# The second feed-forward product as seven block products

## The chip, the cores and the metric

The kernel runs on one core of a Trainium2 chip. The metric is the device time of one execution, in microseconds. TensorE multiplies, VectorE and ScalarE do the elementwise work, GpSimd a few small operations, and SyncE issues most of the DMA transfers between the chip's memory and the on-chip buffers. The engines run side by side and wait for each other on semaphores.

## The reference, cut to what matters

An encoder layer for two sequences of 1024 and 512 tokens, 1536 together, in float32. What matters here is its last part, the feed-forward block:

```python
hid = jnp.square(jax.nn.relu(rms_norm(x, ln2_pre_g) @ w_ff_in))   # (1536,1024) @ (1024,4096)
x = x + rms_norm(hid @ w_ff_out, ln2_post_g)                      # (1536,4096) @ (4096,1024)
```

## The kernel before

The program is a row of stages: `project`, `prepare`, `attend`, `deltanet`, `merge`, `mix_out`, `ff_in`, `ff_out`. Only the last two are touched. Each stage ends with a barrier of all engines, and what a stage leaves goes through scratch tensors in the chip's memory.

Every product is made in split precision. An operand is cast by ScalarE to the short float that TensorE multiplies (`hi`), VectorE subtracts that from the operand (`lo`), and three matmuls stand for one: hi x hi, hi x lo and lo x hi.

`ff_in` makes the first product as seven block products in place of eight (the scheme of Strassen and Winograd). Both operands are halved in both directions; sums of the blocks are multiplied, and sums of the seven results are the four blocks of the output. Tokens are taken in two halves of 768, and each half goes through 16 steps `j` (`NJ`) of 256 output columns, so 32 steps. A step has seven products `q` of 12 matmuls of 384 columns each. TensorE puts them into four PSUM banks A to D, two sets of which alternate. In step `j` VectorE first makes the four weight sums of step `j + 1` (`weight_sums`, lines 2458 to 2465), and then, beside product `q`, the low part of weight block `q` of step `j + 1` (`weight_lo`, line 2446) and the sums of results: `part`, `both`, `mixed`, then the four blocks of the output in `stage` (`c22`, `c11`, `c21`, `c12`; lines 2511 to 2532). ScalarE keeps the first product (`kept`), casts the weights of step `j + 1` and, at the end of a step, cuts the outputs at zero and squares them, each in two instructions of 768 columns (`squares`). TensorE's product 5, the sixth, waits for `both`, since it takes its bank over.

SyncE's queue is in order. In step `j` it loads the weights of step `j + 2` into one of two buffers `w_raw` (line 2333) and then stores the step's output, `stage`, to `hid_s` (line 2355), after ScalarE's squares; then comes step `j + 1`. VectorE's `weight_sums` waits for the load, `c22` for the store two steps back. The load is 1024 pieces of 1 KB, the store 768 of 1 KB. Two transfers of `project` serve as measures below: the load of its weights, 1024 pieces of 1 KB too (line 262), and the write of a tile of 128 turned tokens to `ht_s`, 1024 pieces of 512 B (line 299).

`ff_out` makes the second product plainly. Each half of the 1024 output columns is one pass: its weights, 32 blocks of the contraction of 512 columns, stay in SBUF as `w2_hi` and `w2_lo`, and 12 tiles of 128 tokens go by, 96 matmuls of 512 columns each. Weights and hidden tiles come through a ring of four buffers of 512 KB, are cast by ScalarE (lines 2726, 2735) and split by VectorE (2765, 2771). At the start of a pass the weights come part by part, and the first two tiles are multiplied as they arrive. The first pass's results go to a scratch tensor and come back in the second, where ScalarE sums the squares, GpSimd makes the reciprocal root, and VectorE scales and adds the residual.

Of the kernel before, what the change touches and what calls it, by code (L numbers as in the profile page):

```python
# [117 lines left out]
def uses(u, t, per):  # L118

    return (t + (2 - u)) * (per // 2)  # L120
# [2117 lines left out]
def ff_in(nc, io):  # L2238
# [19 lines left out]
    X_OF = [X11, T1, T2, X12, X21, X11, X22]  # L2258
    X_SUM = {1: "t1", 2: "t2", 3: "t3", 5: "t4"}
# [3 lines left out]
    with ExitStack() as ctx:  # L2263
# [8 lines left out]
        stage = c.sb("ff_stage", [P, 2, 2 * TB, 2, P])  # L2272
# [8 lines left out]
                 "c21_done", "c22_done", "c12_done", "row1_cut", "row0_cut", "row1_done", "row0_done")  # L2281
# [42 lines left out]
        with nc.Block("ff_in") as block:  # L2324
            @block.sync
            def _(sp):
# [61 lines left out]
            def _(act):  # L2388
# [20 lines left out]
                def squares(u, j):  # L2409
# [3 lines left out]
                    act.activation(stage[:, u, :, 1], stage[:, u, :, 1], ACT.Relu).then_inc(s["row1_cut"], 1)  # L2413
                    act.wait_ge(s["c11_done"], j + 1)
                    act.wait_ge(s["c12_done"], j + 1)
                    act.activation(stage[:, u, :, 0], stage[:, u, :, 0], ACT.Relu).then_inc(s["row0_cut"], 1)
                    act.wait_ge(s["row1_cut"], j + 1)
                    act.activation(stage[:, u, :, 1], stage[:, u, :, 1], ACT.Square).then_inc(s["row1_done"], 1)
                    act.wait_ge(s["row0_cut"], j + 1)
                    act.activation(stage[:, u, :, 0], stage[:, u, :, 0], ACT.Square).then_inc(s["row0_done"], 1)  # L2420
# [5 lines left out]
                def step(u, j, half):  # L2426
                    for q in range(Q):
                        if q == 0:

                            act.wait_ge(s["product"], j * Q + 1)  # L2430
                            if not known(j, 0):
                                act.wait_ge(s["c11_done"], j)
# [10 lines left out]
            def _(dve):  # L2443
# [43 lines left out]

                weight_sums(0, 0)
# [11 lines left out]
                def step(u, j, half):  # L2500
# [4 lines left out]
                    for q in range(Q):  # L2505
                        if q == 2:
                            dve.wait_ge(s["product"], count(j, 2))
                            if not known(j, 0):
                                dve.wait_ge(s["p1_p6_p5"], j)
                            dve.wait_ge(s["p1_kept"], j + 1)  # L2510
                            dve.tensor_tensor(part[:], kept[:], bank(u, BANK_B), ALU.add).then_inc(s["p1_p6"], 1)
                        if q == 3:
                            dve.wait_ge(s["product"], count(j, 3))
                            dve.wait_ge(s["p1_p6"], j + 1)
                            if not known(j, 0):
                                dve.wait_ge(s["c12_done"], j)
                            dve.tensor_tensor(both[:], part[:], bank(u, BANK_C), ALU.add).then_inc(s["p1_p6_p7"], 1)
                            dve.tensor_tensor(mixed[:], part[:], bank(u, BANK_D), ALU.add).then_inc(s["p1_p6_p5"], 1)
# [3 lines left out]
                            dve.tensor_tensor(stage[:, u, TB:2 * TB, 1], tiles(both[:]), tiles(bank(u, BANK_D)), ALU.add).then_inc(s["c22_done"], 1)  # L2522
                        if q == 4:
                            dve.wait_ge(s["product"], count(j, 4))
                            dve.tensor_tensor(stage[:, u, 0:TB, 0], tiles(kept[:]), tiles(late_bank(u, j, BANK_A)), ALU.add).then_inc(s["c11_done"], 1)
                        if q == 5:
                            dve.wait_ge(s["product"], count(j, 5))
                            dve.tensor_tensor(stage[:, u, 0:TB, 1], tiles(both[:]), tiles(late_bank(u, j, BANK_C)), ALU.add).then_inc(s["c21_done"], 1)
                        if q == 6:
                            dve.wait_ge(s["product"], count(j, 6))  # L2530
                            dve.wait_ge(s["p1_p6_p5"], j + 1)
                            dve.tensor_tensor(stage[:, u, TB:2 * TB, 0], tiles(mixed[:]), tiles(late_bank(u, j, BANK_D)), ALU.add).then_inc(s["c12_done"], 1)
# [17 lines left out]
                steps(dve, step)  # L2550
    end_phase(nc, c)


def ff_out(nc, io):

    KF = DFF // P
    HC = D // 2
    UNIT = 1024
    RING = 4
    WK, HK = UNIT // HC, UNIT // P
    PARTS = KF // WK
    UNITS = PARTS + 4 * NT
    MID = PARTS // 2


    w_parts = [("w", n) for n in range(PARTS)]
    h_chunks = [("h", n) for n in range(4)]
    OPENING = (h_chunks[0:1] + w_parts[:MID] + h_chunks[1:3] + w_parts[MID:] + h_chunks[3:],
               w_parts[:MID] + h_chunks[0:1] + w_parts[MID:] + h_chunks[1:])

    ARRIVED = []
    for order in OPENING:
        sizes = [1 if kind == "w" else 2 for kind, _ in order]
        ARRIVED.append({item: sum(sizes[:n + 1]) for n, item in enumerate(order)})
    with ExitStack() as ctx:  # L2580
        c = Core(nc, ctx, "ff_out")
        whi = c.sb("w2_hi", [P, KF, HC], F32R)
        wlo = c.sb("w2_lo", [P, KF, HC], F32R)
        raw = c.sb("ff_raw", [P, RING, UNIT])
        hhi = c.sb("hid_hi", [P, 2, KF // 2, P], F32R)
        hlo = c.sb("hid_lo", [P, 2, KF // 2, P], F32R)
        y0 = c.sb("y_half", [P, 2, HC])
        h = c.sb("h_in", [P, 2, D])
        out = c.sb("y_out", [P, D])
        gain = c.sb("gain_g", [P, D])  # L2590
        stat = c.sb("stat_g", [P, 2, 4])
        mhalf = c.sb("mhalf_g", [P, 1])

        acc = c.ps("y_ps", [P, 4, 512])
        junk = c.ps("squares_g", [P, 2, HC])
        raw_in = [c.sem(f"raw_in{n}") for n in range(RING)]
        y_stored, h_in = c.sems2("y_stored"), c.sems2("h_in")
        names = ("const_in", "mhalf_done", "passed", "hi_done", "lo_done", "products", "w_passed", "squared", "sum_done", "ms_done",
                 "rstd_done", "acc_used", "normed", "added", "out_stored")
        s = {n: c.sem(n) for n in names}  # L2600

        def opens(t):
            return isinstance(t, int) and t < 2

        def bank(u, t):
            return 2 + t if opens(t) else u

        def ring(eng, w_unit, h_unit, done):

            def opening(half):
                for kind, n in OPENING[half]:
                    first = half * UNITS + ARRIVED[half][kind, n] - (1 if kind == "w" else 2)
                    if kind == "w":
                        w_unit(half, n, first)
                        if half and n == PARTS - 1:
                            done(0, 1, NT - 1)
                    else:
                        for part in range(2):  # L2620
                            h_unit(half, n % 2, n // 2, part, n, (first + part) % RING, first + part)

            def hidden(half, t):
                for kh in range(2):
                    for part in range(2):
                        r = 2 * kh + part
                        h_unit(half, t, kh, part, t * 2 + kh, r, t * 4 + (half * UNITS + PARTS + r))
            for half in range(2):
                opening(half)
                hidden(half, 2)  # L2630
                done(half, 0, 0)
                done(half, 1, 1)
                with eng.Fori(1, NT // 2 - 1) as i:
                    for u in range(2):
                        hidden(half, i * 2 + (u + 1))
                        done(half, u, i * 2 + u)
                hidden(half, NT - 1)
                done(half, 0, NT - 2)
            done(1, 1, NT - 1)

        with nc.Block("ff_out") as block:
            @block.sync
            def _(sp):
                def load_part(half, n, unit):

                    sp.wait_ge(s["lo_done"], unit + 1)
                    sp.dma_start(raw[:, unit % RING].rearrange("p (k j) -> p k j", k=WK),
                                 io["w_ff_out"].rearrange("(k p) n -> p k n", p=P)[:, WK * n:WK * (n + 1), half * HC:(half + 1) * HC]).then_inc(raw_in[unit % RING], 16)

                def load_hidden(half, t, kh, part, chunk, r, unit):  # L2650
                    sp.wait_ge(s["lo_done"], unit + 1)
                    k0 = kh * KF // 2 + part * HK
                    sp.dma_start(raw[:, r].rearrange("p (k j) -> p k j", j=P),  # L2653
# [200 lines left out]
```

## Time and profile before

| | |
|---|---|
| median of the runs shown (3, 2911.95 to 2913.34) | 2913.2 us |
| the profiled execution's own time | 2924.54 us |
| its span, first to last instruction | 2922.5 us |
| mean granted TensorE clock | 0.929 |
| TensorE busy | 2589.8 us, 89% |
| VectorE busy | 1797.8 us, 62% |
| ScalarE busy | 1294.7 us, 44% |
| DMA | 373.68 MB, mean 128 GB/s |

The profile is of one execution, so differences between rows go with 2924.54 and not with the median. Matmuls overlap and their ends are modelled: what one costs is read from the starts of many. A granted clock of 1.00 is 2.4 GHz.

### The profile page before, as it was taken

How to read it: one execution, taken by the hardware profiler on the slowest of the kernel's cores; microseconds unless marked ns; L12 is line 12 of the kernel's file. 1: busy time of each engine (PE TensorE's matmuls, PEld its weight loads, DVE VectorE, ACT ScalarE, POOL GpSimd, SP SyncE). 2: the span in 40 equal slices, each digit the busy share in tenths (PEclk: the TensorE clock that was granted, in tenths of full speed). 3: DMA queues.
4: the chain of work that ended last, by engine and by line, in shares of the span. 5: the costliest groups of instructions: out<-in, count | busy, mean ns of one | idle time of the engine just before them, and what ended most of it. 6: DMA issues, size and time to landing. Idle time of an engine off the chain costs nothing. (4 is left out here: it accounts for less than half of the span.)

```text
span 2922.5 us, 40598 instructions
## 1 busy us (share of the span) xinstructions
PE 2589.8 (89%) x14236; PEld 2344.8 (80%) x14236; DVE 1797.8 (62%) x3494; ACT 1294.7 (44%) x2461; POOL 321.9 (11%) x358
## 2 busy tenths in 40 slices
PE   5999999985689977999868889499999969998998
PEld 4999989985567767888856768499999958887887
DVE  6689879966678877666534433577887742224333
ACT  4464434534578854653424033345555542223221
POOL 0110000006600012111103223000000000000000
PEclk7999999997789987897889989799999989999999
DMA  3443533328400023223135654354444364346443
GB/s 120 136 151 132 170 99 119 127 97 226 153 3 12 12 82 109 104 77 110 73 134 188 184 208 167 130 169 126 126 126 126 111 213 130 101 133 208 169 152 104
DMA packets 272664, 373.68 MB, mean 128 GB/s; under 512 B 29376, under 2 KB 213568, under 8 KB 267520
## 3 DMA queue, kind: packets, MB, share of 16 engines
q1 hardware_dynamic: 235504, 339.22, 35.8%
q10 hardware_dynamic: 37008, 32.48, 3.3%
q8 instruction: 90, 1.47, 0.2%
q14 instruction: 62, 0.51, 0.1%
HBM read 262.04 MB, written 108.82 MB: 127 GB/s over the span
## 5 line engine op out<-in xcount | busy, mean ns | idle before, releaser
L389 PE MATMUL proj_ps<-x_hi,win_hi 128*128 128x384 f32 x1064 | 363.1, 341 | 37.5 <-DVE win_lo L573 22.3
L389 PE MATMUL proj_ps<-x_lo,win_hi 128*128 128x384 f32 x1064 | 360.3, 339 | 0.0
L389 PE MATMUL proj_ps<-x_hi,win_lo 128*128 128x384 f32 x1064 | 360.1, 338 | 0.0
L2383 PE MATMUL ff_ps<-ffx_hi,w_hi 128*128 128x384 f32 x896 | 303.1, 338 | 33.9 <-DVE w_lo L2446 28.6
L2681 PE MATMUL y_ps<-w_hi,hid_hi 128*128 128x512 f32 x768 | 301.7, 393 | 31.0 <-DVE w_lo L2765 21.3
L2771 DVE TENSOR_TENSOR hid_lo<-ff_raw,hid_hi 128x1024 fp32r<-128x1024 f32 x96 | 113.9, 1223 | 328.3 <-ACT hid_hi L2735 328.2
L2383 PE MATMUL ff_ps<-ffx_lo,w_hi 128*128 128x384 f32 x896 | 302.1, 337 | 0.0
L2383 PE MATMUL ff_ps<-ffx_hi,w_lo 128*128 128x384 f32 x896 | 301.9, 337 | 0.0
L2681 PE MATMUL y_ps<-w_lo,hid_hi 128*128 128x512 f32 x768 | 300.5, 391 | 0.0
L2681 PE MATMUL y_ps<-w_hi,hid_lo 128*128 128x512 f32 x768 | 300.3, 391 | 0.0
L2735 ACT ACTIVATE hid_hi<-ff_raw 128x1024 fp32r<-128x1024 f32 x96 | 97.3, 1053 | 359.9 <-PE y_ps L2681 330.7
L389 PEld LDWEIGHTS proj_ps<-x_hi,win_hi 128*128 128x128 f32 x1064 | 203.3, 191 | 41.7 <-DVE x_lo L577 22.8
L389 PEld LDWEIGHTS proj_ps<-x_lo,win_hi 128*128 128x128 f32 x1064 | 203.5, 191 | 0.0
L389 PEld LDWEIGHTS proj_ps<-x_hi,win_lo 128*128 128x128 f32 x1064 | 203.3, 191 | 0.0
L2383 PEld LDWEIGHTS ff_ps<-ffx_hi,w_hi 128*128 128x128 f32 x896 | 170.6, 190 | 36.4 <-DVE ffx_lo L2450 29.3
L2681 PEld LDWEIGHTS y_ps<-w_hi,hid_hi 128*128 128x128 f32 x768 | 145.2, 189 | 64.8 <-DVE w_lo L2765 23.2
L2383 PEld LDWEIGHTS ff_ps<-ffx_lo,w_hi 128*128 128x128 f32 x896 | 170.4, 190 | 0.0
L2383 PEld LDWEIGHTS ff_ps<-ffx_hi,w_lo 128*128 128x128 f32 x896 | 170.3, 190 | 0.0
L2681 PEld LDWEIGHTS y_ps<-w_hi,hid_lo 128*128 128x128 f32 x768 | 145.2, 189 | 30.5
L2681 PEld LDWEIGHTS y_ps<-w_lo,hid_hi 128*128 128x128 f32 x768 | 145.3, 189 | 29.8
L460 ACT ACTIVATE win_hi<-win_raw 128x512 fp32r<-128x512 f32 x152 | 95.4, 630 | 110.3 <-PE proj_ps L389 110.2
L2398 ACT ACTIVATE w_hi<-w_sums 128x512 fp32r<-128x512 f32 x128 | 80.2, 629 | 127.3 <-PE ff_ps L2383 118.1
(291 smaller groups left out, 5425.1 us busy)
## 6 DMA issues: line engine op xcount, KB each, us to landing
ff_raw<-s_hid_s SPq DMA_DIRECT2D x96, 512.0 KB, 5.0
win_raw<-in_w_in SPq DMA_DIRECT2D x38, 1024.0 KB, 5.2
w_raw<-in_w_ff_in SPq DMA_DIRECT2D x32, 1024.0 KB, 7.2
pack_in<-s_dn_s SPq DMA_DIRECT2D x24, 1024.0 KB, 7.3
s_hid_s<-ff_stage SPq DMA_DIRECT2D x32, 768.0 KB, 4.4
ff_raw<-in_w_ff_out SPq DMA_DIRECT2D x32, 512.0 KB, 4.8
s_gate_s<-proj_stage SPq DMA_DIRECT2D x32, 384.0 KB, 6.0
s_dn_s<-dn_pack SPq DMA_DIRECT2D x12, 1024.0 KB, 5.1
```

What stands on the lines that cost most here:

```text
L389: mm = pe.matmul(out, w[:, q, k], x[:, q, k], start=k == 0 and first == 0, stop=k == KH - 1 and first == 2)
L460: act.activation(whi[:, q], source(j % 2, q), ACT.Copy).then_inc(s["w_hi"], 1)
L2383: mm = pe.matmul(out, w[:, q, k], x[:, q, k], start=k == 0 and first == 0, stop=k == KH - 1 and first == 2)
L2398: act.activation(whi[:, q], source(u, q), ACT.Copy).then_inc(s["w_hi"], 1)
L2681: mm = pe.matmul(acc[:, bank(u, t)], x[:, (t if opens(t) else kh), k], y[:, w], start=w == 0 and first == 0, stop=w == KF - 1 and first == 2)
L2735: act.activation(hhi[:, t if opens(t) else kh, part * HK:(part + 1) * HK].rearrange("p k j -> p (k j)"), raw[:, r], ACT.Copy).then_inc(s[" ...
L2771: dve.tensor_tensor(hlo[:, b, ks].rearrange("p k j -> p (k j)"), raw[:, r], f32(hhi[:, b, ks]).rearrange("p k j -> p (k j)"), ALU.subtract ...
```

## The change

`ff_out` is rewritten as seven block products too. The contraction is cut into even and odd blocks of 128, the output columns into two halves, the tokens into six pairs of tiles (`m`). For each of seven weight blocks or sums of blocks `q`, all six pairs go by: 42 products of 48 matmuls. One weight block lies in `w2_hi` and `w2_lo`; during the last pair of a block (`LATE`) each eighth of it (a unit) is replaced by the next block's as soon as TensorE has passed it. VectorE makes the weight sums in place (`weight_sum`) from loaded parts and adds the products up in `y_acc`, which holds the whole output.

The sums of the hidden operand are made in `ff_in`: VectorE adds four sums of 384 columns to `stage` (`hidden_sums`), in the next step, ahead of its second `weight_lo`, and the store waits for them and writes seven blocks of three tiles to a new scratch tensor `hq_s`, one piece of 128 floats for each partition, block and tile. In exchange TensorE adds products 4 to 6 onto what lies in their banks, so that VectorE's `mixed` goes, except in the first step, and `c11` becomes one ScalarE cut from PSUM.

The core of the diff (the rest of `ff_out` is replaced whole; of it stand here the constants, SyncE's order, TensorE's loop and VectorE's part):

```diff
-        stage = c.sb("ff_stage", [P, 2, 2 * TB, 2, P])
+        stage = c.sb("ff_stage", [P, 2, 8, TB, P])
...
-                    sp.wait_ge(s["row0_done"], j + 1)
-                    sp.wait_ge(s["row1_done"], j + 1)
+                    sp.wait_ge(s["h_sum"], j * 4 + 4)
                     f = j - NJ * half
-                    t0 = 2 * TB * half
-                    sp.dma_start(io["hid_s"][t0:t0 + 2 * TB, :, bass.ds(f * 2, 2), :].rearrange("t p a j -> p t (a j)"),
-                                 stage[:, u].rearrange("p t a j -> p t (a j)")).then_inc(stored[u], 16)
+                    sp.dma_start(io["hq_s"][half][:, :, :, bass.ds(f, 1), :].rearrange("o m p a j -> p (o m) (a j)"),
+                                 stage[:, u, H11:HS4 + 1].rearrange("p o m j -> p (o m) j")).then_inc(stored[u], 16)
...
+                        fresh = q < 4 or known(j, 0)
...
-                                mm = pe.matmul(out, w[:, q, k], x[:, q, k], start=k == 0 and first == 0, stop=k == KH - 1 and first == 2)
+                                mm = pe.matmul(out, w[:, q, k], x[:, q, k], start=fresh and k == 0 and first == 0, stop=k == KH - 1 and first == 2,
+                                               skip_group_check=not fresh)
...
+                        if q == 4 and not known(j, 0):
+                            act.wait_ge(s["product"], count(j, 4))
+                            act.wait_ge(s["c22_done"], j + 1)
+                            act.activation(stage[:, u, H11], tiles(bank(u, BANK_A)), ACT.Relu).then_inc(s["c11_done"], 1)
...
+                def hidden_sums(u, j):
+
+                    dve.wait_ge(s["row1_done"], j + 1)
+                    dve.wait_ge(s["row0_done"], j + 1)
+                    dve.tensor_tensor(stage[:, u, HS1], stage[:, u, H21], stage[:, u, H22], ALU.add).then_inc(s["h_sum"], 1)
+                    dve.tensor_tensor(stage[:, u, HS3], stage[:, u, H11], stage[:, u, H21], ALU.subtract).then_inc(s["h_sum"], 1)
+                    dve.wait_ge(s["h_sum"], j * 4 + 1)
+                    dve.tensor_tensor(stage[:, u, HS2], stage[:, u, HS1], stage[:, u, H11], ALU.subtract).then_inc(s["h_sum"], 1)
+                    dve.wait_ge(s["h_sum"], j * 4 + 3)
+                    dve.tensor_tensor(stage[:, u, HS4], stage[:, u, H12], stage[:, u, HS2], ALU.subtract).then_inc(s["h_sum"], 1)
+
+                def mixed_at(q):
+                    return q == 1
...
+                        if mixed_at(q) and not known(j, 0):
+                            hidden_sums(1 - u, j - 1)
...
+    KP = DFF // (2 * P)
+    NM = NT // 2
+    NQ = 7
+    NP = NQ * NM
+    UNITS = 8
+    KU = KP // UNITS
+    HALVES = 2
+    KH = KP // HALVES
+    HRING = 3
+    PARTS = 4
+    BANKS = 6
+    P1, P5, P6, P4, P7, P3, P2 = range(NQ)
+    LOADED = {P1: B11, P7: B22, P3: B22, P2: B21}
+    ADDED = {P5: B12, P6: B22, P4: B21, P7: B12}
+    LATE = NM - 1
...
+                load_hidden(0)
+                load_weights(P1, 0)
+                load_weights(P1, 1)
+                load_hidden(1)
+                load_weights(P1, 2)
+                load_weights(P1, 3)
+                load_hidden(2)
                 sp.dma_start(gain[:], io["ln2_post_g"][0].partition_broadcast(P)).then_inc(s["const_in"], 16)
+                for n in range(NP):
+                    q, m = where(n)
+                    for x in (2 * n + 3, 2 * n + 4):
+                        if x < HALVES * NP:
+                            load_hidden(x)
+                    if q + 1 < NQ and m < PARTS:
+                        load_weights(q + 1, m)
...
+                    for i in range(UNITS):
+                        if i % 4 == 0:
+                            pe.wait_ge(s["h_lo"], 2 * n + i // 4 + 1)
+                        if m == 0:
+                            pe.wait_ge(s["w_lo"], UNITS * q + i + 1)
+                        x = (2 * n + i // 4) % HRING
+                        for k in range(i * KU, (i + 1) * KU):
+                            for first, (a, b) in enumerate(((hhi, whi), (hhi, wlo), (hlo, whi))):
+                                mm = pe.matmul(bank(n), a[:, x, k % KH], b[:, k], start=k == 0 and first == 0, stop=k == KP - 1 and first == 2)
...
+                for n in range(NP):
+                    q, m = where(n)
+                    if n + 1 < NP:
+                        hidden_lo(2 * n + 2)
+                    if m != LATE and n:
+                        combine(n - 1)
+                    if m == LATE and q + 1 < NQ:
+                        for i in range(4):
+                            weight_lo(q + 1, i)
+                    if q + 1 in ADDED and 1 <= m <= PARTS:
+                        weight_sum(q + 1, m - 1)
+                    if n + 1 < NP:
+                        hidden_lo(2 * n + 3)
+                    if m == LATE and q + 1 < NQ:
+                        for i in range(4, UNITS):
+                            weight_lo(q + 1, i)
+                    if m == LATE:
+                        combine(n - 1)
+                    if q == P3:
+                        finish(m)
+                    elif q == P2 and m:
+                        finish(NM + m - 1)
```

## Rows read from the trace of the kernel before

**Rows 1.** The page: busy time of each engine; the chain that ended last, by engine.

```profile
PE 2589.8 (89%) x14236; PEld 2344.8 (80%) x14236; DVE 1797.8 (62%) x3494; ACT 1294.7 (44%) x2461; POOL 321.9 (11%) x358
...
PE 16%; DMA 2%; DVE 1%; ACT 0%; issue 0%; SPq 0%; POOL 0%; POOLq 0%; DVEq 0%; ACTq 0%
```

**Rows 2.** Stretches: length, busy us of each engine, granted clock, DMA share, GB/s.

```profile
1960.00:2010.00 50.00, 50.00 (x290) 50.00 (x290) 37.09 (x62) 25.55 (x42) 0.00 (x0) 1.00 0.46 140
...
2110.00:2160.00 50.00, 47.22 (x269) 46.29 (x268) 46.12 (x69) 30.28 (x44) 0.00 (x0) 1.00 0.42 130
...
2353.00:2372.00 19.00, 0.44 (x3) 0.12 (x1) 3.87 (x4) 6.28 (x7) 0.10 (x1) 0.65 0.55 195
2372.00:2412.00 40.00, 35.78 (x145) 28.04 (x146) 26.00 (x22) 21.73 (x22) 0.00 (x0) 0.95 0.88 283
2412.00:2515.00 103.00, 103.00 (x455) 85.23 (x455) 23.61 (x20) 22.85 (x26) 0.00 (x0) 1.00 0.37 117
...
2619.00:2660.00 41.00, 32.98 (x144) 26.36 (x142) 26.64 (x22) 23.96 (x24) 0.00 (x0) 0.95 0.78 264
```

**Rows 3.** The chain that ended last, in order of time: start, us, what.

```profile
2411.74 207.07 PE y_ps L2681 x912
...
2660.19 253.26 PE y_ps L2681 x1104
2913.45 0.02 issue
```

**Rows 4.** Timeline of one `ff_in` step, VectorE and ScalarE: start, us, instruction.

```profile
2000.40 0.55 DVE L2532 TENSOR_TENSOR ff_stage<-ff_mixed,ff_ps 128x384 f32<-128x384 f32 x1 [0.72 <-PE ff_ps L2383]
...
2001.68 0.69 DVE L2458 TENSOR_TENSOR w_sums<-w_raw 128x512 f32<-128x512 f32 x1
...
2002.28 0.68 DVE L2459 TENSOR_TENSOR w_sums<-w_raw 128x512 f32<-128x512 f32 x1
...
2002.88 0.69 DVE L2461 TENSOR_TENSOR w_sums<-w_sums,w_raw 128x512 f32<-128x512 f32 x1
...
2003.15 0.83 ACT L2420 ACTIVATE ff_stage<-ff_stage 128x768 f32<-128x768 f32 x1
...
2003.70 0.69 DVE L2465 TENSOR_TENSOR w_sums<-w_raw,w_sums 128x512 f32<-128x512 f32 x1
...
2008.72 0.55 DVE L2517 TENSOR_TENSOR ff_both<-ff_part,ff_ps 128x384 f32<-128x384 f32 x1 [0.72 <-PE ff_ps L2383]
...
2009.20 0.55 DVE L2518 TENSOR_TENSOR ff_mixed<-ff_part,ff_ps 128x384 f32<-128x384 f32 x1
...
2014.96 0.56 DVE L2532 TENSOR_TENSOR ff_stage<-ff_mixed,ff_ps 128x384 f32<-128x384 f32 x1 [0.72 <-PE ff_ps L2383]
```

**Rows 5.** Timeline of SyncE's queue in that step: the store, then the load.

```profile
2004.15 0.39 SPq L2355 DMA_DIRECT2D s_hid_s<-ff_stage  x1
2005.09 0.38 SPq L2333 DMA_DIRECT2D w_raw<-in_w_ff_in  x1
```

**Rows 6.** DMA from 2000 to 2014.55: GB/s in 40 slices; the load's us to landing.

```profile
GB/s 0 0 0 0 0 0 0 0 0 0 0 0 0 17 329 349 338 355 253 262 206 282 341 276 228 256 363 388 374 341 87 0 0 0 0 0 0 0 0 0
...
w_raw<-in_w_ff_in SPq DMA_DIRECT2D x1, 1024.0 KB, 6.5
```

**Rows 7.** DMA from 200 to 208, in `project`: first a lone write, then a lone load.

```profile
GB/s 15 0 0 0 0 0 131 307 292 289 289 289 289 287 294 154 0 0 0 0 0 0 0 0 0 0 46 143 184 317 266 353 369 384 384 389 394 379 384 379
...
win_raw<-in_w_in SPq DMA_DIRECT2D x1, 1024.0 KB, 4.8
s_ht_s<-x_tok SPq DMA_DIRECT2D x1, 512.0 KB, 3.2
```

**Rows 8.** Timeline: SyncE's first issue in `ff_out`.

```profile
2361.20 0.36 SPq L2666 DMA_DIRECT2D gain_g<-in_ln_post_g  x1
```

**Rows 9.** The page's costliest groups: the split of hidden tiles in `ff_out`.

```profile
L2771 DVE TENSOR_TENSOR hid_lo<-ff_raw,hid_hi 128x1024 fp32r<-128x1024 f32 x96 | 113.9, 1223 | 328.3 <-ACT hid_hi L2735 328.2
...
L2735 ACT ACTIVATE hid_hi<-ff_raw 128x1024 fp32r<-128x1024 f32 x96 | 97.3, 1053 | 359.9 <-PE y_ps L2681 330.7
```

More of the change, by code:

```diff
@@ L2576, in ff_out @@
[L2576 to L2579, printed above, removed]
+    NQ = 7
[6 more added lines that the diff above has]
+    PARTS = 4
+    KPART = KP // PARTS
+    BANKS = 6
+    H11, H12, H22, HS1, HS2, HS3, HS4 = range(7)
+    P1, P5, P6, P4, P7, P3, P2 = range(NQ)
+    OPERAND = {P1: H11, P5: HS1, P6: HS2, P4: H22, P7: HS3, P3: HS4, P2: H12}
@@ L2586, in ff_out @@
[L2586 to L2589, printed above, removed]
+        whi = c.sb("w2_hi", [P, KP, HC], F32R)
+        wlo = c.sb("w2_lo", [P, KP, HC], F32R)
+        wraw = c.sb("w2_raw", [P, KP, HC])
+        part = c.sb("w2_part", [P, 2, KPART, HC])
+        y = c.sb("y_acc", [P, NM, 2, D])
+        hraw = c.sb("hid_raw", [P, HRING, KH, P])
+        hhi = c.sb("hid_hi", [P, HRING, KH, P], F32R)
@@ L2590, in ff_out @@
+        hlo = c.sb("hid_lo", [P, HRING, KH, P], F32R)
         gain = c.sb("gain_g", [P, D])
-        stat = c.sb("stat_g", [P, 2, 4])
+        stat = c.sb("stat_g", [P, NTILES, 3])
         mhalf = c.sb("mhalf_g", [P, 1])
[L2594 to L2599, printed above, removed]
@@ L2600, in ff_out @@
-        s = {n: c.sem(n) for n in names}
[L2602 to L2639, printed above, removed]
@@ new lines, in ff_out @@
+        acc = c.ps("y_ps", [P, BANKS, 512])
+        junk = c.ps("squares_g", [P, D])
+        h = part.rearrange("p a k n -> p (a k n)").rearrange("p (r d) -> p r d", d=D)
+        h_in = [c.sem(f"h_in{n}") for n in range(HRING)]
+        w_in = [c.sem(f"w_in{n}") for n in range(PARTS)]
+        part_in = c.sems2("part_in")
+        res_in = [c.sem(f"res_in{n}") for n in range(4)]
+        names = ("const_in", "mhalf_done", "h_hi", "h_lo", "w_hi", "w_lo", "w_sum", "half", "passed", "act_read", "dve_read", "u2_done",
+                 "squared", "ms_done", "rstd_done", "normed", "added", "y_stored")
@@ new lines, in ff_out, with where, bank, quarter @@
+        s = {n: c.sem(n) for n in names}
+        w2 = io["w_ff_out"].rearrange("(k two p) n -> two p k n", two=2, p=P)
+        def where(n):
+            return n // NM, n % NM
+        def bank(n):
+            return acc[:, n % BANKS]
+        def quarter(m, i, k):
+            return y[:, m, i, k * HC:(k + 1) * HC]
+        def sums_to(q, i):
+            return PARTS * sorted(ADDED).index(q) + i + 1
+        def loads_to(q):
+            return 16 * (sorted(LOADED).index(q) + 1)
+        def tile_of(idx):
+            m, i = idx % NM, 1 - idx // NM
+            return m, i, m // 3 * 6 + 3 * i + m % 3
@@ L2643, in _ @@
             def _(sp):
[L2644 to L2653, printed above, removed]
-                                 io["hid_s"][bass.ds(t, 1)].rearrange("a p k j -> p (a k) j")[:, k0:k0 + HK, :]).then_inc(raw_in[r], 16)
@@ L2669, in _ @@
+                for idx in range(NTILES - 2, NTILES):
+                    store(idx)
+                sp.wait_ge(s["y_stored"], 16 * NTILES)
             @block.tensor
             def _(pe):
-                pe.sem_inc(s["products"], 2)
-                def products(u, t, kh, parts=None, passed=False):
-                    for n in range(kh * MID, (kh + 1) * MID):
-                        if parts:
-                            pe.wait_ge(s["lo_done"], parts[n] + RING)
-                        for w in range(WK * n, WK * (n + 1)):
-                            k = w - kh * KF // 2
-                            for first, (x, y) in enumerate(((hhi, whi), (hhi, wlo), (hlo, whi))):
-                                mm = pe.matmul(acc[:, bank(u, t)], x[:, (t if opens(t) else kh), k], y[:, w], start=w == 0 and first == 0,
-                                               stop=w == KF - 1 and first == 2)
-                        if passed:
-                            mm.then_inc(s["w_passed"], 1)
-                    if passed:
-                        pe.wait_ge(s["w_passed"], (kh + 1) * MID)
-                        pe.sem_inc(s["products"], 1)
-                    else:
-                        mm.then_inc(s["products"], 1)
@@ new lines, in take, with square @@
+                def take(n):
+                    q, m = where(n)
+                    if q > P5:
+                        return
+                    act.wait_ge(s["half"], 2 * n + 2)
+                    if q == P1:
+                        act.activation(y[:, m, 0].rearrange("p (k n) -> p k n", k=2), along(bank(n), 1, 2), ACT.Copy).then_inc(s["act_read"], 1)
+                    else:
+                        act.activation(quarter(m, 1, 1), bank(n), ACT.Copy).then_inc(s["act_read"], 1)
+                def square(idx):
+                    m, i, t = tile_of(idx)
+                    act.wait_ge(s["dve_read"], (P7 if i else P2) * NM - NM + m + 1)
+                    if idx:
+                        act.wait_ge(s["squared"], idx)
+                    act.activation(junk[:], y[:, m, i], ACT.Square, accum_out=stat[:, idx, 0:1]).then_inc(s["squared"], 1)
@@ new lines, in _ @@
+                hidden_hi(0)
+                for i in range(UNITS):
+                    weight_hi(P1, i)
+                    if i == 3:
+                        hidden_hi(1)
+                for n in range(NP):
+                    q, m = where(n)
+                    if m != LATE and n:
+                        take(n - 1)
+                    if n + 1 < NP:
+                        hidden_hi(2 * n + 2)
+                    if m == LATE and q + 1 < NQ:
+                        for i in range(4):
+                            weight_hi(q + 1, i)
+                    if n + 1 < NP:
+                        hidden_hi(2 * n + 3)
+                    if m == LATE and q + 1 < NQ:
+                        for i in range(4, UNITS):
+                            weight_hi(q + 1, i)
+                    if m == LATE:
+                        take(n - 1)
+                    if q == P3:
+                        square(m)
+                    elif q == P2 and m:
+                        square(NM + m - 1)
@@ new lines, in weight_sum @@
+                def weight_sum(q, i):
+                    nth = sums_to(q, i) - 1
+                    dve.wait_ge(part_in[nth % 2], 16 * (nth // 2 + 1))
+                    if q in LOADED:
+                        dve.wait_ge(w_in[i], loads_to(q))
+                    else:
+                        dve.wait_ge(s["w_lo"], UNITS * (q - 1) + 2 * i + 2)
+                    r, p = wraw[:, i * KPART:(i + 1) * KPART].rearrange("p k n -> p (k n)"), part[:, nth % 2].rearrange("p k n -> p (k n)")
+                    a, b = (p, r) if q in (P5, P6) else (r, p)
+                    dve.tensor_tensor(r, a, b, ALU.subtract).then_inc(s["w_sum"], 1)
@@ new lines, in combine @@
+                def combine(n):
+                    q, m = where(n)
+                    if q == P1:
+                        return
+                    c11, c12, c21, c22 = quarter(m, 0, 0), quarter(m, 0, 1), quarter(m, 1, 0), quarter(m, 1, 1)
+                    dve.wait_ge(s["half"], 2 * n + 2)
+                    if q >= P6:
+                        dve.wait_ge(s["dve_read"], n - 2 * NM + 1)
+                    if q == P5:
+                        dve.wait_ge(s["act_read"], NM + m + 1)
+                        dve.tensor_tensor(c12, c12, bank(n), ALU.add).then_inc(s["dve_read"], 1)
+                    elif q == P6:
+                        dve.tensor_tensor(c21, c11, bank(n), ALU.add).then_inc(s["u2_done"], 1)
+                        dve.tensor_tensor(c12, c12, bank(n), ALU.add)
+                        dve.wait_ge(s["u2_done"], m + 1)
+                        dve.tensor_tensor(c22, c22, c21, ALU.add).then_inc(s["dve_read"], 1)
+                    elif q == P4:
+                        dve.tensor_tensor(c21, c21, bank(n), ALU.subtract).then_inc(s["dve_read"], 1)
+                    elif q == P7:
+                        dve.tensor_tensor(c21, c21, bank(n), ALU.add)
+                        dve.tensor_tensor(c22, c22, bank(n), ALU.add).then_inc(s["dve_read"], 1)
+                    else:
+                        dst = c12 if q == P3 else c11
+                        dve.tensor_tensor(dst, dst, bank(n), ALU.add).then_inc(s["dve_read"], 1)
```

259 lines of the change are left out of this document (135 added, 124 removed).

## The prediction

> **What bounds the kernel now.** I read the views in this order. The busy table and the chain [rows 1] say that TensorE works for 89% of the span, and that the chain that ends last is mostly matmuls of the second feed-forward product. The stretches [rows 2] then show both feed-forward stages. In steady `ff_in` TensorE is busy throughout at a granted clock of 1.00 (2.4 GHz) and VectorE for 37 of 50 us; in steady `ff_out` TensorE is busy throughout and VectorE for under a quarter. So both go at the speed of their matmuls, except in three places: the gap between the stages, and the two openings of `ff_out`, one for each half of the columns, where DMA is 0.88 and 0.78 busy and TensorE starves. The chain in order of time [rows 3] gives the pace: 912 matmuls in 207.07 us, 0.2270 us each, and 1104 in 253.26, 0.2294 each. Last, the timeline of one `ff_in` step [rows 4, 5] and the DMA rates [rows 6, 7] show what VectorE and SyncE's queue have left there, since the change puts work on both. A step lasts 14.56 us (from the `c12` add at 2000.40 to that at 2014.96): 84 matmuls of 0.1733.
>
> **Second stage: matmuls removed.** Before: 2 halves x 12 token tiles x 32 blocks of the contraction x 3 = 2304 matmuls of 512 columns. After: 7 products x 6 tile pairs x 16 x 3 = 2016 of that shape. The 288 that go are worth 288 x 0.2270 = 65.4 us, if nothing else makes TensorE wait.
>
> **Its openings.** Before, the stage takes 2913.45 - 2361.20 = 552.3 us from SyncE's first issue to the last matmul [rows 3, 8]; 2304 x 0.2270 = 523.0 of it is matmuls at full pace. The other 29.3 is the first opening (50.5 us until 2411.74 for 144 matmuls worth 32.7: 17.9), the second (41.4 us until 2660.19, also for 144: 8.7) and the slower pace after it (2.6). After, there is one opening. Half a tile of hidden (0.52 MB), two weight parts (1.05 MB each), another half tile and two more parts, 5.24 MB, come in that order. The first opening before moved 283 GB/s at 0.88 busy [rows 2]; I take 300. Around a transfer lie 1.5 us (in `ff_in`, 7.44 from a store's issue to the landing of the load behind it, of which the two move bytes for 5.95, 16.4 slices of 0.364 [rows 5, 6]). So the last part lands at 1.5 + 5.24/0.300 = 19.0 us; a ScalarE cast (1.05), two VectorE differences (1.22 each) [rows 9] and six matmuls end the first product at 24.0. The 41 others take 41 x 48 x 0.2270 = 446.7. The stage then takes 470.7 and saves **81.5 us**. At 0.2294 a matmul it would be 76.8; at 250 GB/s 3.5 less.
>
> **Handing one weight block to the next.** Both weight buffers are single. In the last of a block's six products TensorE frees a unit of it every 6 x 0.227 = 1.36 us, ScalarE casts the next block's unit (1.05), VectorE makes its low part (1.22). VectorE has 8 such there, two hidden differences (1.22 each) and a combination of up to three 512-column adds (about 0.7 each, as the 512-column sums of [rows 4]): 14.3 us against a product's 10.9. It runs 3.4 us into the next product, whose eighth unit is needed only after 7 x 1.36 = 9.5. So I cost the six changes at nothing; the cover is the length of a product. Were it gone, and nothing converted before a block ends, each would cost eight differences, 9.8 us, 59 in all. In other products VectorE has 2.4 + 2.1 and at most one 2048-column weight difference (twice 1.22), 6.9 of 10.9. Loads are 1.05 MB of hidden and up to 2.1 MB of weights a product: 289 GB/s in four products of one block, 193 or less elsewhere; each half of hidden is asked for over 10 us ahead. The end (an add, one square, two GpSimd operations, scale, residual) replaces two squares and the same rest: +0.3.
>
> **First stage: VectorE.** A step loses the `mixed` and `c11` adds and gains four 384-column sums. By starts from one to the next [rows 4], an add of that width takes 0.48, and 0.2 more where it needs the one just before it: 2.2 us in, 0.9 out. In sequence: after the fourth product (seen at 2008.72) TensorE has one more, of 2.08 us, and then needs `both`, about 10 us after the `c12` add; with the sums in front of the second weight difference `both` still starts at 8.3 and ends at 8.9. So the sums cost nothing while weights arrive as before; 37 busy of 50 leave the room. At the change of token halves, where TensorE already idles 2.8 of 50 us beside a VectorE busy for 46 [rows 2], two steps pay the 1.3 us: **+2.5**.
>
> **First stage: the store, and the load behind it.** Here I expect a loss. SyncE's queue issues the hidden store of step j and then the weight load for step j+3, in order, so the load waits for what the store waits for. Before, that is ScalarE's last square: it ends at 2003.98, the store goes at 2004.15, the load at 2005.09 and it lands 6.5 later, at 2011.6 [rows 4 to 6]. The next weight sums want such a load at 2001.68 + 14.56 = 2016.2: 4.6 us to spare. After, the store waits for the fourth sum, and VectorE makes the sums after the weight sums, which wait for the load before. That closes a loop. From the start of the weight sums: 2.62 for them, 0.60 for the first weight difference, the fourth sum ends at 5.40, the store goes 0.17 later. The store is now seven blocks of three tiles: 7 x 3 x 128 = 2688 pieces of 512 B, 1.376 MB, where it was 768 of 1 KB, 0.786 MB. No row has such a store. The nearest is the 512 KB write of 512 B pieces alone on SyncE's queue, 289 GB/s [rows 7]; the old one ran at 343 [rows 6]. So it takes 4.76 us for 2.29, and the load lands 7.44 + 2.47 = 9.91 us after the store's issue. The next weight sums start 15.5 us after the last: 0.95 more than a step, and TensorE stalls that long before its sixth product. The loop runs for 14 weight sets in the first half and 13 in the second (at the change of halves weight sums come late in the step, which cuts it); in each, 1.1 us of slack goes first (the 8.9 above against 10): 27 x 0.95 - 2.2 = **+23.5 us**. Bounds: with the store at 343 GB/s the turn is 14.75 and the loss 3; with each piece as dear as one of 1 KB, 2688 x 2.29/768 = 8.0 us, the turn is 18.7 and the loss 110. The write of 512 B pieces lies near the first end, so I take its rate.
>
> The Trainium skill, "DMA: Bandwidth & Descriptors", section Queues, rings and completion order, says that on each DMA engine descriptors are consumed in ring order, which speaks against this change: the load doesn't pass the larger store. The trace agrees (a load lands 6.5 us after its issue behind a store, 4.8 with the queue free [rows 6, 7]). The same page, section Specifications, gives 512 B as the least transfer for line rate; by that the new store would cost no more per byte than the old one, and the sum would be 20 us lower. The rows differ, 289 against 343.
>
> **Between the stages.** After the last matmul come the add, ScalarE's cut (now half as wide: -0.3) and squares, then newly the sums (2.2) and the larger store (+2.5), which the stage's end waits for: **+4.5**, exposed, as TensorE does nothing there [rows 2].
>
> **Sum.** -81.5 + 0.3 + 2.5 + 23.5 + 4.5 = -50.7. The profiled execution took 2924.5 (span 2922.5), 11 above the median of the runs; I take the difference off the median: 2913.2 - 50.7 = 2862.5 us.
>
> **Rivals.** (a) The loop doesn't bind, since the store is as quick as one of 1 KB pieces or the sums come earlier. The 23.5 falls away: 2839, with quick loads at the opening 2834. For it: DMA moves nothing for over half of a step [rows 6]. Against it: the 289 row. Chance 0.22. (b) The turn is up to 1.3 us longer, as reads start slowly behind many small writes (206 to 262 GB/s where the old store gives way to the load [rows 6]), or `ff_out` waits 10 to 20 us for loads: 2880 to 2905. Chance 0.13. (c) Slower: the store pays by the piece. This decides from a store of 6.7 us (40 ns a piece on each of 16 engines; the row gives 28), where the loss is 74 and all is used up; at 8.0 us the kernel takes 2950. The row speaks against it. Chance 0.05. (d) The change of weight blocks isn't hidden: 59 more, 2921. Against it: the releases by unit and 6 us of slack. Chance 0.02. That the matmuls don't go is excluded; the loops state their number.
>
> **How the numbers follow.** The forecast, 2848 to 2880, has 0.58, then (a) 0.22, (b) 0.13, (c) and (d) 0.07. For 8 in 10 the range takes in (a) to its floor and part of (b): 2834 to 2890. About 0.2% (6 us) is what a measurement of this kernel can tell from no change. Faster: the forecast, (a) and (b), less a little where (b) adds up, 0.92; same 0.02; slower 0.06.
>
> **What would show it.** Right: 2016 matmuls in the second stage, 0.227 us apart, with one opening; in `ff_in` a step of some 15.5 us, TensorE idle before the sixth product until `both`, and VectorE's weight sums waiting for the `w_raw` load. A step of 14.56 is (a). A hidden store that lands 8 us or more after its issue is (c), and idle TensorE ended by `w_lo` at the start of a block is (d). I am wrong, above all, if the store's rate isn't that of the 512 KB sample, or if loads of the second stage come late.

## The result, and the profile after

| | before | after |
|---|---|---|
| median of the runs | 2913.27 us (4 runs, 2911.95 to 2916.72) | 2874.24 us (4 runs, 2865.92 to 2880.09) |
| ratio | 1 | 0.9862, 95% interval 0.9838 to 0.9885 |
| profiled execution, span | 2922.5 us | 2877.7 us |
| start of `ff_in`, its first DMA issue | 1851.4 us | 1840.3 us |
| `ff_in`, to the first issue of `ff_out` | 509.8 us | 560.2 us |
| `ff_out`, from there to the end of the span | 561.3 us | 477.2 us |

The kernel is faster by 39 us, where 50.7 were forecast; 2874.2 lies in the range. The stages ahead of `ff_in` are unchanged, yet in the nine profiles of this study `ff_in` starts between 1831 and 1851 us. So the terms below are read from the two stages, and totals are compared as ratios to runs of the kernel before on the same chip. In the profiles `ff_out` gains 84.1 and `ff_in` loses 50.4; the other 11.1 of the spans' difference lie ahead of them, where no instruction was changed.

The page after: busy time by engine, and the chain by engine.

```profile
PE 2514.2 (87%) x13948; PEld 2277.2 (79%) x13948; DVE 1902.5 (66%) x3630; ACT 1317.2 (46%) x2480; POOL 318.7 (11%) x346
...
PE 16%; DMA 0%; DVE 0%; ACT 0%; POOLq 0%; issue 0%; SPq 0%; POOL 0%; ACTq 0%; DVEq 0%
```

Stretches after (columns as in [rows 2]): two of steady `ff_in`, the change of token halves, one of `ff_out`.

```profile
1960.00:2010.00 50.00, 46.60 (x266) 45.73 (x265) 36.02 (x63) 24.43 (x41) 0.00 (x0) 1.00 0.54 158
2010.00:2060.00 50.00, 45.95 (x263) 45.08 (x262) 35.56 (x62) 24.08 (x40) 0.00 (x0) 1.00 0.53 151
...
2110.00:2160.00 50.00, 44.23 (x233) 42.56 (x233) 45.09 (x65) 30.77 (x44) 0.00 (x0) 0.93 0.41 118
...
2510.00:2560.00 50.00, 50.00 (x222) 41.40 (x221) 31.42 (x28) 20.14 (x22) 0.00 (x0) 1.00 0.47 155
```

In steady `ff_in`, where TensorE had no gap before, it now idles 3.4 to 4 us in 50, in these two stretches at an unchanged clock of 1.00 (in three others, 1910 to 1960, 2160 to 2210 and 2310 to 2360, it is 0.97). VectorE is no busier than before in the same 50 us: it waits too. `ff_out` has no gap.

The chain after, in order of time (start, us, what): all of the second stage's matmuls are one unbroken piece, 458.63 / 2016 = 0.2275 us each.

```profile
2409.93 458.63 PE y_ps L2745 x2016
2868.56 0.02 issue
```

What `ff_in` waits for after (us in all, times, longest):

```profile
DVE w_sums L2467 <- DMA w_raw<-in_w_ff_in: 62.7, 27, 3.5
...
PE ff_ps L2384 <- DVE ff_both L2537: 34.6, 25, 3.0
```

These are the two waits that the prediction named: the weight sums wait 27 times for the weight load, and TensorE for `both`. The timeline of two steps after, VectorE first, then SyncE's queue, and the DMA rate from 2021 to 2033 in 40 slices of 0.3 us:

```profile
1999.73 0.69 DVE L2467 TENSOR_TENSOR w_sums<-w_raw 128x512 f32<-128x512 f32 x1 [2.63 <-DMA w_raw<-in_w_ff_in]
...
2004.49 0.56 DVE L2506 TENSOR_TENSOR ff_stage<-ff_stage 128x384 f32<-128x384 f32 x1
...
2006.64 0.54 DVE L2537 TENSOR_TENSOR ff_both<-ff_part,ff_ps 128x384 f32<-128x384 f32 x1
...
2015.57 0.69 DVE L2467 TENSOR_TENSOR w_sums<-w_raw 128x512 f32<-128x512 f32 x1 [2.42 <-DMA w_raw<-in_w_ff_in]
...
2031.71 0.69 DVE L2467 TENSOR_TENSOR w_sums<-w_raw 128x512 f32<-128x512 f32 x1 [2.73 <-DMA w_raw<-in_w_ff_in]
...
2048.28 0.69 DVE L2467 TENSOR_TENSOR w_sums<-w_raw 128x512 f32<-128x512 f32 x1 [3.15 <-DMA w_raw<-in_w_ff_in]
```

```profile
2005.22 0.39 SPq L2355 DMA_DIRECT2D s_hq_s<-ff_stage  x1
2006.17 2.25 SPq L2335 DMA_DIRECT2D w_raw<-in_w_ff_in  x1
2021.05 0.39 SPq L2355 DMA_DIRECT2D s_hq_s<-ff_stage  x1
...
2037.21 0.39 SPq L2355 DMA_DIRECT2D s_hq_s<-ff_stage  x1
```

```profile
GB/s 0 0 0 116 312 290 287 288 294 290 290 290 292 290 287 217 288 193 177 179 191 256 364 355 324 256 338 372 386 379 307 85 55 34 0 0 0 0 0 0
```

The turn, from weight sums to weight sums, is 15.84, 16.14 and 16.57 us, 16.18 in the mean. The fourth sum starts 4.76 us after the weight sums and ends at 5.32; the store goes 5.49 after them (5.57 forecast). From the store's issue to the next weight sums it is 10.35, 10.66 and 11.07 us (9.91 forecast). The store runs at 287 to 294 GB/s, as priced, for its first 3.5 us. The four slices at 177 to 193 behind that are still the store: its pieces are of 512 B and the load's of 1 KB, and from 2026 to 2027 pieces of 512 B go by (368 in 0.19 MB). The same store keeps its rate to the end where no load is queued behind it, as in the run load_first below. The packets of one us near the store's end, first in the changed kernel, then in load_first:

```profile
DMA packets 368, 0.19 MB, mean 189 GB/s; under 512 B 2, under 2 KB 368, under 8 KB 368
...
DMA packets 566, 0.29 MB, mean 290 GB/s; under 512 B 0, under 2 KB 566, under 8 KB 566
```

Us to landing, in the median from 1900 to 2300, of store and load: before, after, and the store in load_first (load long landed) and in first_late (load issued 3.85 us behind it):

```profile
w_raw<-in_w_ff_in SPq DMA_DIRECT2D x28, 1024.0 KB, 7.2
s_hid_s<-ff_stage SPq DMA_DIRECT2D x28, 768.0 KB, 4.4
...
s_hq_s<-ff_stage SPq DMA_DIRECT2D x24, 1344.0 KB, 7.0
w_raw<-in_w_ff_in SPq DMA_DIRECT2D x24, 1024.0 KB, 9.8
...
s_hq_s<-ff_stage SPq DMA_DIRECT2D x26, 1344.0 KB, 6.2
...
s_hq_s<-ff_stage SPq DMA_DIRECT2D x27, 1344.0 KB, 6.6
```

So the store lands 0.8 us later with the load right behind it than alone, and the load 2.6 us later than before.

### The profile page after: what moved, and what is told of

Read it like the earlier page. It is cut to its first block and busy times, and to the rows that moved or that the text cites. A ratio compares the mean times of both kernels' runs of the same rounds, so it can differ in the third digit from the quotient of the medians.

```text
span 2877.7 us, 39729 instructions
## 1 busy us (share of the span) xinstructions
PE 2514.2 (87%) x13948; PEld 2277.2 (79%) x13948; DVE 1902.5 (66%) x3630; ACT 1317.2 (46%) x2480; POOL 318.7 (11%) x346
## 5 line engine op out<-in xcount | busy, mean ns | idle before, releaser
L2745 PE MATMUL y_ps<-w_hi,hid_hi 128*128 128x512 f32 x672 | 262.2, 390 | 21.5 <-DVE w_lo L2822 21.5
L2745 PE MATMUL y_ps<-w_hi,hid_lo 128*128 128x512 f32 x672 | 261.9, 390 | 0.0
L2745 PE MATMUL y_ps<-w_lo,hid_hi 128*128 128x512 f32 x672 | 261.9, 390 | 0.0
L2818 DVE TENSOR_TENSOR hid_lo<-hid_raw,hid_hi 128x1024 fp32r<-128x1024 f32 x84 | 102.8, 1224 | 191.7 <-ACT hid_hi L2757 191.7
L2757 ACT ACTIVATE hid_hi<-hid_raw 128x1024 fp32r<-128x1024 f32 x84 | 88.8, 1057 | 254.3 <-PE y_ps L2745 239.8
L2745 PEld LDWEIGHTS y_ps<-w_hi,hid_hi 128*128 128x128 f32 x672 | 126.5, 188 | 48.0 <-issue 21.8
L2745 PEld LDWEIGHTS y_ps<-w_lo,hid_hi 128*128 128x128 f32 x672 | 126.5, 188 | 26.5
L2745 PEld LDWEIGHTS y_ps<-w_hi,hid_lo 128*128 128x128 f32 x672 | 126.4, 188 | 26.2
```

Source lines behind the costliest of these rows:

```text
L2745: mm = pe.matmul(bank(n), a[:, x, k % KH], b[:, k], start=k == 0 and first == 0, stop=k == KP - 1 and first == 2)
L2757: act.activation(flat(hhi[:, x % HRING]), flat(hraw[:, x % HRING]), ACT.Copy).then_inc(s["h_hi"], 1)
L2818: dve.tensor_tensor(flat(hlo[:, r]), flat(hraw[:, r]), flat(f32(hhi[:, r])), ALU.subtract).then_inc(s["h_lo"], 1)
```

## The experiments

Two things could be at work: a loop through SyncE's order (store waits for the sums, load for the store, weight sums for the load), or simply too much in a step (VectorE's sums, 0.59 MB more to store, small pieces). The first four runs separate these.

**The load ahead of the store** (label load_first). SyncE stores the step before only after it has issued the next load:

```diff
                         load_w(u, j + (2 - NJ * ((j + 2) // NJ)) if isinstance(j, int) else j + (2 - NJ * half))
+                    if not known(j, 0):
+                        store(1 - u, j, (j - 1) // NJ if isinstance(j, int) else half)
...
-                    sp.wait_ge(s["h_sum"], j * 4 + 4)
-                    f = j - NJ * half
+                def store(u, after, half):
+                    sp.wait_ge(s["h_sum"], after * 4)
+                    f = after - (NJ * half + 1)
...
                 steps(sp, step)
+                store(1, 2 * NJ, 1)
```

> SyncE's order alone is changed: the weight load of step j+2 is issued before the store of step j-1, so it no longer waits for VectorE's sums. Loop theory (the load behind the store behind the sums behind the weight sums sets a turn of some 16.1 us): the step goes back to 14.56 us, weight sums wait for no load, and the 27 turns give back about 1.55 us each: 42 us, 2832 us. Rival (too much work for a step, on VectorE or in DMA bytes, whatever the order): steps stay near 16 us, 2874 within 8.

Measured: 2839.79 us, ratio 0.9759 (0.9735 to 0.9784); `ff_in` takes 519.1 us. SyncE's timeline and a stretch of `ff_in`:

```profile
2000.37 0.39 SPq L2359 DMA_DIRECT2D s_hq_s<-ff_stage  x1
2009.42 0.38 SPq L2335 DMA_DIRECT2D w_raw<-in_w_ff_in  x1
2014.93 0.39 SPq L2359 DMA_DIRECT2D s_hq_s<-ff_stage  x1
```

```profile
1960.00:2010.00 50.00, 50.00 (x291) 50.00 (x290) 38.84 (x67) 26.83 (x46) 0.00 (x0) 1.00 0.55 160
```

A step is 14.56 us again and TensorE has no gap, with the same sums on VectorE, the same bytes and the same pieces. That is the loop, and it cost 560.2 - 519.1 = 41 us of `ff_in`. The rival falls. (The load also lands sooner here, 5.4 us after its issue, with no store ahead of it; no_sums below shows that this is not what counts.)

**The sums later in the step** (sums_late), SyncE's order as in the changed kernel:

```diff
                 def mixed_at(q):
-                    return q == 1
+                    return q == 4
```

> SyncE's order as in the changed kernel; the four sums are made beside product 4 and not beside product 1, where VectorE has idle time. Loop theory: the fourth sum ends about 8.7 us after the start of the weight sums and not 5.3, so the turn grows by 3.4 us to some 19.5, 27 times: 92 us more, 2965 us. Rival (VectorE too full ahead of the sixth product): TensorE gets its sum of results earlier, so 2874 or less, down to 2835.

Measured: 2979.27 us, ratio 1.0227 (1.0192 to 1.0261), `ff_in` 652.5 us. The same four sums, put where VectorE has time, make the kernel slower than the one before. SyncE's timeline:

```profile
2003.91 0.39 SPq L2355 DMA_DIRECT2D s_hq_s<-ff_stage  x1
...
2023.53 0.39 SPq L2355 DMA_DIRECT2D s_hq_s<-ff_stage  x1
...
2042.79 0.39 SPq L2355 DMA_DIRECT2D s_hq_s<-ff_stage  x1
```

The turn is 19.6 and 19.3 us, as the loop says.

**The store in large pieces** (big_pieces), order and sums as in the changed kernel:

```diff
-                    sp.dma_start(io["hq_s"][half][:, :, :, bass.ds(f, 1), :].rearrange("o m p a j -> p (o m) (a j)"),
-                                 stage[:, u, H11:HS4 + 1].rearrange("p o m j -> p (o m) j")).then_inc(stored[u], 16)
+                    sp.dma_start(flat_hq[half][bass.ds(f, 1)].rearrange("a p x -> p (a x)"),
+                                 stage[:, u, H11:HS4 + 1].rearrange("p o m j -> p (o m j)")).then_inc(stored[u], 16)
```

> Order and place of the sums as in the changed kernel; the store writes the same 1.376 MB, but 10.75 KB in one piece for each partition, into a scratch of another layout, so that the second stage reads hidden values in a wrong order. If the pieces of 512 B are dear in themselves (289 GB/s, and a slow start of the load behind them at 180 to 190 GB/s): a store of some 3.5 us, a load that starts at once, a turn of 14.0 to 14.8, and 2832 to 2842 us. If only the bytes and the order count: the turn shrinks by 0.3 at most, 2866 us or more.

Measured: 2839.23 us, ratio 0.9769 (0.9745 to 0.9792), `ff_in` 520.1 us. DMA from 2002 to 2020 in slices of 0.45 us, and the two transfers to landing:

```profile
GB/s 0 0 0 0 0 0 0 0 0 0 0 0 0 167 502 454 335 263 502 239 263 215 160 219 335 282 305 389 387 325 48 0 0 0 0 0 0 0 0 0
...
s_hq_s<-ff_stage SPq DMA_DIRECT2D x1, 1344.0 KB, 5.8
w_raw<-in_w_ff_in SPq DMA_DIRECT2D x1, 1024.0 KB, 8.2
```

The store lands after 5.8 us where it took 7.0 and the load after 8.2. The turn then just fits into a step, and 40 of the 41 us go: the weight sums still wait 23 times for the load, 16.7 us in all, but TensorE loses next to nothing by it. So order and size count together: it takes the order to close the loop, and the pieces to make it longer than a step. Half of the expectation fell: the store's pieces go by for 4.6 us and not 3.5. Its end is slow here too: from 2011 to 2012, where the rate is down to 160 to 263 GB/s, the 25 packets are its pieces of 10.75 KB, and the load's only come from 2012 on.

**GpSimd makes the sums** (gpsimd_sums), order as in the changed kernel. `hidden_sums` moves, unchanged, from VectorE to a loop over the steps on GpSimd.

> The four sums are made by GpSimd as soon as the squares are done, SyncE's order unchanged. Loop theory: the store no longer hangs on the weight sums, so lateness doesn't add up from step to step; if GpSimd's four sums take up to 5 us, steps of 14.56 us and 2832 us. Rival (DMA bytes or order cost 1.5 us a step with or without the link to VectorE's weight sums): 2874 within 8. If GpSimd's sums take over 7 us each step: between.

Measured: 2891.21 us, ratio 0.994 (0.9917 to 0.9963), `ff_in` 575.3 us: slower than with VectorE. My expectation failed. VectorE and GpSimd in its timeline:

```profile
2011.82 0.69 DVE L2467 TENSOR_TENSOR w_sums<-w_raw 128x512 f32<-128x512 f32 x1 [1.91 <-DMA w_raw<-in_w_ff_in]
2011.95 1.45 POOL L2581 TENSOR_TENSOR ff_stage<-ff_stage 128x384 f32<-128x384 f32 x1 [10.69 <-ACT ff_stage L2423]
2012.43 1.52 DVE L2468 TENSOR_TENSOR w_sums<-w_raw 128x512 f32<-128x512 f32 x1
...
2016.72 1.50 DVE L2455 TENSOR_TENSOR w_lo<-w_raw,w_hi 128x512 fp32r<-128x512 f32 x1
2018.15 0.68 DVE L2455 TENSOR_TENSOR w_lo<-w_sums,w_hi 128x512 fp32r<-128x512 f32 x1
```

VectorE's adds from SBUF go from 0.69 us to as much as 1.5 while GpSimd adds, and the four sums take 5.8 us here. I had overlooked that the store still hangs on the weight sums, by way of TensorE and one step later: store, load 10.5, weight sums to `both` 8.0, two products and `c12` 5.1, squares 3.4, sums 5.9, store: 32.9 us for two steps, 16.4 each, which is the distance of the stores in this run. Three more runs test the theory so mended.

**No sums at all** (no_sums). The four sums are left out; order and store stay:

```diff
-                        if mixed_at(q) and not known(j, 0):
-                            hidden_sums(1 - u, j - 1)
...
-                    sp.wait_ge(s["h_sum"], j * 4 + 4)
+                    sp.wait_ge(s["h_sum"], 1)
+                    sp.wait_ge(s["row0_done"], j + 1)
+                    sp.wait_ge(s["row1_done"], j + 1)
```

> The four sums are left out (GpSimd writes zeros in their place once), the store of seven blocks in 512 B pieces and SyncE's order stay, and the store waits for ScalarE's squares as before the change. The load still lands some 10.5 us after the store's issue. If it is the link through VectorE's sums and weight sums that closes the loop: store, load 10.5, weight sums to the sum both 5.0, two products and the c12 add 5.1, squares 3.4, store: 24 us for two steps, less than 29.1, so steps of 14.56, ff_in 512 to 518 us, 2831 to 2839 us. If the larger store ahead of the load costs its 1.5 us a step whatever the store waits for: 2872.

Measured: 2826.59 us, ratio 0.9705 (0.9672 to 0.9737), `ff_in` 509.6 us. SyncE's queue, and the load's landing:

```profile
2012.86 0.39 SPq L2357 DMA_DIRECT2D s_hq_s<-ff_stage  x1
2013.81 2.39 SPq L2335 DMA_DIRECT2D w_raw<-in_w_ff_in  x1
2027.38 0.39 SPq L2357 DMA_DIRECT2D s_hq_s<-ff_stage  x1
```

```profile
w_raw<-in_w_ff_in SPq DMA_DIRECT2D x28, 1024.0 KB, 9.9
```

The load lands as late after its issue as in the changed kernel, behind the same store in the same pieces, and nothing is lost. It is what the store waits for that counts.

**GpSimd's sums with the load ahead** (gpsimd_first): the edits of gpsimd_sums and load_first together.

> GpSimd makes the sums and SyncE issues the weight load before the store. In the run with GpSimd's sums and the load behind, VectorE's 512-column sums took 1.5 us in place of 0.69 while GpSimd worked, and store, load 10.5, weight sums to both 8.0, to c12 5.1, squares 3.4, GpSimd's sums 5.9 made 32.9 us for two steps, 16.4 each. If that two-step loop was the cost: with the load in front the step is 14.56 again and the kernel takes 2840 to 2850 us (3.6 more than with VectorE at the end of the stage, some more at the change of halves). If VectorE's slowness costs by itself: 2875 or more.

Measured: 2833.58 us, ratio 0.9736 (0.969 to 0.9782), `ff_in` 525.0 us, stores 14.56 us apart. VectorE is still slowed; without the link that and the later sums cost only some 6 us over load_first, at the change of halves and the end.

**The load ahead, and the sums later** (first_late): the edits of load_first and sums_late together.

> Both edits together: SyncE issues the weight load before the store, and VectorE makes the four sums beside product 4. With the load in front the place of the sums should no longer matter for the load (the same move cost 71 us and more with the load behind). Loop theory: ff_in 514 to 519 us against 519.1 with the load in front alone, since at the change of token halves the sums no longer stand ahead of the sixth product: 2832 to 2840 us. If the place of the sums costs by itself: 2900 or more.

Measured: 2829.11 us, ratio 0.9717 (0.9686 to 0.9748), `ff_in` 513.9 us, `ff_out` 478.0. SyncE's queue in it:

```profile
2009.73 0.39 SPq L2359 DMA_DIRECT2D s_hq_s<-ff_stage  x1
2013.58 0.38 SPq L2335 DMA_DIRECT2D w_raw<-in_w_ff_in  x1
2024.28 0.39 SPq L2359 DMA_DIRECT2D s_hq_s<-ff_stage  x1
```

The move that made the changed kernel 3.7% slower takes 5 us off `ff_in` here. This version beats both kernels: by 2.8% the one before, and by 1.5% (0.9717 against 0.9862) the changed one.

## Why the prediction was right, and where it was off

- **Matmuls and openings of the second stage.** Forecast -81.5 and +0.3 at the end; the profiles give 561.3 - 477.2 = 84.1. 2016 matmuls at 0.2275 (0.2270 assumed) in one piece. The opening was quicker: the first product ends 20.3 us after the first issue (2400.51) and not 24.0, the last matmul 468.1 and not 470.7. Its loads moved 349 GB/s from 2400 to 2432, where 300 was assumed.
- **Handing over of weight blocks.** Costed at nothing, and nothing it was: the one wait for `w_lo` in the stage is the opening (21.5 us), and the chain has no break at any block.
- **VectorE's sums in the first stage.** That they cost nothing in a steady step, if weights come in time, holds: load_first has the same sums in the same place and no gap. At the change of halves it is a term too small: 2.5 was forecast, two steps paying 1.3. From the `c12` add of the 13th step to that of the 20th it is 105.55 us before (2073.20 to 2178.75) and 112.52 in load_first (2066.12 to 2178.64), so 7.0. TensorE waits there five times for `both`, 5.2 us in all, where it waited once before, 1.3 us. The opening of `ff_in` and its second step are 1.9 us shorter than before, for which no run gives the reason.
- **The store and the load behind it.** The mechanism was right, in each of its links. Its size was the term mis-sized: +23.5 forecast, 41 measured in the profiles. The turn is 16.18 us and not 15.5, so 1.62 over a step and not 0.95; 27 x 1.62 - 2.2 = 41.5. Of the 0.7 missed the sums are no part (5.49 for 5.57). What fell short is the 9.91 us from the store's issue to the load's landing, 10.69 in these turns and 10.54 in the mean of 18 steady ones. Its base, 7.44, was read from one step [rows 5, 6], and that is the quickest of the 20 steady steps before: they take 7.44 to 8.39, 7.84 in the mean, and the load's landing is 7.2 in the median where 6.5 was read. The larger part of the miss, 0.4, is this. What the larger store adds was nearly right, 10.54 - 7.84 = 2.70 where 2.47 was forecast, but by luck: both stores were priced at one steady rate, without the slow end. From first piece to last the new one takes 5.6 us and not 4.76 (4.9 in load_first, alone), the old one about 3.1 and not 2.29 (to the 16 packets under 512 B that stand at a store's end here, alone or not), and the two errors cancel. Rival (b) had a longer turn, up to 1.3 us, for another reason: reads that start slowly behind small writes. It is the writes that end slowly when the load is queued behind them, and behind pieces of 10.75 KB too, so small pieces alone are not the reason. Why stays open.
- **Between the stages.** +4.5 forecast. Before, from the last `c12` add of `ff_in` (2353.47) to the first issue of `ff_out` (2361.20 [rows 8]) it was 7.7 us; after, from 2388.47 to 2400.51, it is 12.0: +4.3.
- **Sum.** -84.1 + 41.0 + 7.0 - 1.9 + 4.3 = -33.7 in the profiles, -39.0 in the medians; forecast -50.7. Taken off 2913.2, the two stages alone would give 2879.5, just inside the range that ends at 2880, so some luck is in the median's place in it. The profiled execution after is one of the slower two of its four (2879.5); that the loop's length differs between executions is not shown.

## What to carry to other kernels

A queue that issues in order, as SyncE's does here, makes every transfer wait for what the one ahead waits for. When a store is made to wait for one more step of work, follow the load behind it to whoever needs it: if that is the engine that does the new work, a loop is closed, and its length, not the engine's busy share, sets the pace. Such a loop is cut by exchanging two lines in the queue, and where the work then goes is free again: moved to a later product, the same four sums cost 92 us more of the first stage in one order (652.5 for 560.2) and 5 us less in the other (513.9 for 519.1).

## What the runs showed of the hardware

- While GpSimd adds from SBUF, VectorE's adds with two SBUF operands (128x512) take 1.3 to 1.5 us for 0.69 in the step of gpsimd_sums shown; GpSimd's own, 128x384, take 1.0 to 1.5. VectorE's adds with an operand in PSUM keep their 0.54 to 0.56 beside GpSimd's (gpsimd_first, at 1999.50 and 2001.07). The Trainium skill, "SBUF — State Buffer", section Who interferes with whom, names a port pair that the two share when VectorE has two SBUF inputs; the trace agrees.
- A store of 2688 pieces of 512 B takes 4.9 us from its first piece to its last with nothing queued behind it (load_first) and 5.6 with a load issued right behind it on the same queue: its end runs at 177 to 193 GB/s, where it ran at 290.
- SyncE's issue of the weight load takes 2.25 to 2.7 us right behind that store in the steps shown, and 0.38 with the store long gone (load_first), behind the same bytes in large pieces (big_pieces) or behind the old store of 768 pieces [rows 5].
- In sums_late, where TensorE idles up to 6.8 us a step, the mean granted clock falls to 0.86 between 1960 and 2010 and 0.95 between 2210 and 2260, so a part of each was run at the lower level (1.2 GHz); with the gaps of the changed kernel, 3.0 us at most, it is 1.00 (2.4 GHz) in both, and 0.97 in other steady stretches.
